# A two-layer decoder step: moved residual loads in layer 0's output product, and a moved turn of the first key tiles

**Trace summary.** The page is one execution under the profiler, slowest core; times in us unless marked ns, Lnnn a source line. Parts: engine busy times, 40 slices in busy tenths (PEclk is TensorE's granted clock), DMA queues, the critical chain, the costliest instruction groups (busy, mean ns, idle before and its releaser), DMA issues. The chain is left out here.

```text
span 1879.2 us, 34414 instructions
## 1 busy us (share of the span) xinstructions
PE 1764.7 (94%) x13824; PEld 1466.9 (78%) x13824; DVE 832.7 (44%) x1210; ACT 511.7 (27%) x985; POOL 625.9 (33%) x526
## 2 busy tenths in 40 slices
PE   5999999999999999889999999889999999999898
PEld 1999999999987776679999999846666666665586
DVE  2731613506435568642011001066666667666453
ACT  3310110101121222320000010145555555555411
POOL 2423223223348878522222223232122111112530
PEclk9999999999999999989999999999999999999999
DMA  9223323242166544325432345278888988987742
GB/s 342 89 78 119 95 96 103 84 146 77 39 214 218 187 136 146 108 74 133 119 95 72 106 156 165 82 253 307 312 308 317 320 312 315 317 309 256 272 127 75
DMA packets 202169, 332.66 MB, mean 177 GB/s; under 512 B 34977, under 2 KB 135994, under 8 KB 199651
## 3 DMA queue, kind: packets, MB, share of 16 engines
q1 hardware_dynamic: 172147, 288.24, 46.5%
q10 hardware_dynamic: 29864, 42.22, 6.4%
HBM read 285.95 MB, written 44.45 MB: 176 GB/s over the span
## 5 line engine op out<-in xcount | busy, mean ns | idle before, releaser
L100 PE MATMUL ps<-actH,w_hi_a 128*128 128x352 f32 x1656 | 362.7, 327 | 0.0
L86 POOL CAST w_hi_a<-w_raw_a 128x1024 fp32r<-128x1024 f32 (+1 forms) x129 | 137.4, 1065 | 674.9 <-PE ps L100 560.7
L100 PE MATMUL ps<-actH,w_lo_a 128*128 128x352 f32 x1656 | 357.4, 323 | 0.0
L100 PE MATMUL ps<-actL,w_hi_a 128*128 128x352 f32 x1656 | 357.0, 324 | 0.0
L88 POOL TENSOR_TENSOR w_lo_a<-w_raw_a,w_hi_a 128x1024 fp32r<-128x1024 f32 (+1 forms) x129 | 315.1, 2443 | 10.4
L100 PEld LDWEIGHTS ps<-actH,w_hi_a 128*128 128x128 f32 x1656 | 280.5, 189 | 13.6 <-issue 13.4
L100 PEld LDWEIGHTS ps<-actH,w_lo_a 128*128 128x128 f32 x1656 | 284.6, 188 | 0.0
L100 PEld LDWEIGHTS ps<-actL,w_hi_a 128*128 128x128 f32 x1656 | 281.9, 188 | 0.0
L2282 DVE COPY KT<-ps 128x512 f32<-128x512 f32 x128 | 88.3, 691 | 202.2 <-PE ps L1966 201.9
L1858 POOL TENSOR_SCALAR diag<-ident,rinv 128x128 f32<-128x128 f32 x128 | 75.8, 603 | 257.7 <-DVE rinv L2232 257.7
L1966 PE MATMUL ps<-ident,K 128*128 128x128 f32 x992 | 133.0, 279 | 29.6 <-issue 15.6
(11 more groups left out here) (248 smaller groups left out, 2299.2 us busy)
## 6 DMA issues: line engine op xcount, KB each, us to landing
V<-in_cache_v_dram SPq DMA_DIRECT2D x128, 512.0 KB, 5.4
K<-in_cache_k_dram SPq DMA_DIRECT2D x124, 512.0 KB, 6.2
w_raw_a<-in_a_out_w_dram SPq DMA_DIRECT2D x48, 512.0 KB, 3.6
ada<-in_ada_w_dram SPq DMA_DIRECT2D x16, 1024.0 KB, 7.1
w_raw_a<-in_a_in_w_dram SPq DMA_DIRECT2D x32, 512.0 KB, 5.9
g_d<-g ACTq DMA_DIRECT2D x16, 528.0 KB, 2.7
mov_t<-g_d SPq DMA_DIRECT2D x16, 528.0 KB, 4.7
ada<-in_ada_w_dram SPq DMA_DIRECT2D x16, 512.0 KB, 4.9
```

Of the source, the lines that this page charges most:

```text
L86: pool.tensor_copy(high, raw).then_inc(w["hi_ready"], 1)
L100: mm = pe.matmul(acc[:, c, 0:CH], wt[:, j % SPL, k, :], act[:, k0 + k, c * CH:(c + 1) * CH], start=first and k == 0 and s == 0, stop=last ...
```

**Old kernel.**

- median of 3 runs: 1879.55 us (1878.88 to 1881.53)
- profiled execution, own time: 1880.92 us
- its span in the trace: 1879.2 us
- TensorE busy: 1764.7 us, 94%
- VectorE busy: 832.7 us, 44%
- GpSimd busy: 625.9 us, 33%
- ScalarE busy: 511.7 us, 27%
- mean granted TensorE clock: 0.989 of full speed

**Reference program.**

```python
# 1024 prompt tokens and 8 x 4 sample tokens, width 1024, 16 heads of 64
def trunk(x, c, ...):
    for l in range(DEPTH):                                   # 2 layers
        shift, scale, gate = adaln(c, ada_w[l], ada_b[l])
        h = rmsnorm(x, pre_g[l]) * (1 + scale) + shift
        if l < N_A:
            out, hist = pool_mixer(h, ...)                   # ends in (mixed * silu(z)) @ out_w
        else:
            k_new, v_new, logf_new = shared_kv(x, kv_g, kv_w, f_b)
            ...
            qz = h @ b_in_w[j]                               # queries and gate branch
            ...                                              # attention, output product
        x = x + gate * rmsnorm(out, post_g[l])               # the residual is x

def shared_kv(x, kv_g, kv_w, f_b):
    kvf = rmsnorm(x, kv_g) @ kv_w
    k = kvf[..., :W_B]; v = kvf[..., W_B:2 * W_B]
    logf = log_sigmoid(kvf[..., 2 * W_B:] + f_b)             # 16 columns
```

**Patch.** In the output product, SyncE used to issue all three residual loads of a group together: ahead of the last weight tile in groups 1 and 2, behind it in group 0. Now the first tile's residual is issued behind the last weight tile, and the second and third behind the first and second weight tiles of what follows (the next group, or the next product). In the next product, TensorE used to wait for the second sample tile and turn the first key tile to rows, then make the forget product, then turn the second key tile. Now it makes the forget product first, then waits for the sample tile and turns both key tiles.

```diff
+                def residual_load(g, i):
+                    t = TOKEN_GROUPS[g][i]
+                    sp.dma_start(x_in[0:rows_of(t), i, :], x_p[:, t, :] if t < QB else x_s).then_inc(s_x[i], 16)
...
-                        if k == nk - (1 if g == 0 else 2):
+                        if g and k < 2:
+                            residual_load(g - 1, k + 1)
+                        if k == nk - 1:
                             if g == 0:
                                 sp.wait_ge(s_low, nk)
                             else:
                                 sp.wait_ge(normed.turned, g * KD)
-                            for i, t in enumerate(tiles):
-                                sp.dma_start(x_in[0:rows_of(t), i, :], x_p[:, t, :] if t < QB else x_s).then_inc(s_x[i], 16)
+                            residual_load(g, 0)
...
                     stream_weight(sp, w, N0 + j, jobs[N0 + j])
+                    if j < 2:
+                        residual_load(LAST, j + 1)
...
                 normed.pe_sample(pe, 1, x_in)
-                pe.wait_ge(normed.sampled, 2)
-
-                late = kinds[0]
+
+                late = []
                 for n, x in enumerate(kinds):
-                    if n == 1:
-                        pe.wait_ge(s_o, order[late] + 1)
-                        rows.pe(pe, turn[late], o[:, order[late] % 2])
-                        late = x
                     if n < 2:
+                        late.append(x)
                         continue
...
                     product(pe, w, N0 + n, KD, acc[n % 2], actH, actL, 0 if x[0] in "kvf" else KD)
-                    if late:
-                        pe.wait_ge(s_o, order[late] + 1)
-                        rows.pe(pe, turn[late], o[:, order[late] % 2])
-                    late = x if x[0] in "kv" else None
+                    if n == 2:
+                        pe.wait_ge(normed.sampled, 2)
+                    for x0 in late:
+                        pe.wait_ge(s_o, order[x0] + 1)
+                        rows.pe(pe, turn[x0], o[:, order[x0] % 2])
+                    late = [x] if x[0] in "kv" else []
```

**Outcome.** New time over old: 0.9921, so faster.

| | before | after |
|---|---|---|
| median, four runs each | 1879.22 us | 1866.3 us (1865.31 to 1869.76) |
| ratio after to before, 95% interval | | 0.9921 (0.9899 to 0.9943) |
| profiled execution, own time | 1880.92 us | 1866.55 us |
| its span in the trace | 1879.2 us | 1864.8 us |
| TensorE busy | 1764.7 us, 94% | 1762.7 us, 95% |

The kernel is faster by 12.9 us. The instructions are the same and TensorE is busy only 2 us less; most of what went is its idle time. Of the 14.4 us between the two profiled spans 2.2 us lie in attention, which the change doesn't touch; the medians have such differences in them too.

A forecast was written before the change was run, and what follows sets the result against it. TensorE, busy nearly all the span, was taken to bound the kernel. Loads 6.1 us plus turns 5.9 us make 12.0 us, so 1879.5 - 12.0 = 1867.5 us, between 1863.5 and 1872.5 us.

The forecast's parts named there:

- TensorE bounds this stretch: Whole kernel: TensorE is busy nearly all the span, so its idle gaps are kernel time and nothing else sets the end.
- The last weight tile lands 4 us sooner, and two waits go: Output product, groups 1 and 2: weight issued first lands 4 us sooner; TensorE's 3.00 and 2.26 us waits go, 5.3 us.
- The clock after the longer wait, 1.6 us: Output product, after the 3.00 us wait: granted clock of 0.81 over nine microseconds, put at another 1.6 us gained.
- A charge of 0.8 us for the loads between the next weight tiles: Output product: moved loads stand between the next group's first weight tiles, where GpSimd has little slack; minus about 0.8 us.
- The turns moved behind the forget product, 5.9 us: Next product's first tiles: forget product starts at 815.1 without the 4.49 us wait; 15.7 us instead of 21.6, gaining 5.9 us.
- it also escapes the slow stretch: Forget product, started earlier, avoids the stretch where 16 matmuls take 4.00 us at a clock of 0.53.
- The forecast's 11.6 us for 72 matmuls: Forget product at full clock: from 66 matmuls in 10.00 us, its 72 were put at 11.6 us.
- just in time: After the forget product and turns: the next weight, split by about 829, is ready just in time for the next product.
- The sum, 12.0 us: Both gaps together: 6.1 us from the loads and 5.9 us from the turns make 12.0 us saved.
- The way to the other side, residual loads each holding their tile back by 4.2 us: Four full loads between weight tiles make TensorE wait 16 us in all; about 1884 us; chance of slower 0.02.

**Why the prediction came true, and which terms were off.**

The main cause: TensorE lost two separate idle gaps on its own path (waits of 3.00 and 2.26 us for the last weight tiles of two groups, and one of 4.49 us for the second sample tile), with stretches of half clock behind them, and nothing behind them took the time back. From a common tile of the output product to attention's first matmul it took 612.5 us before and 600.5 us in the first profile after (598.9 us in a second), while the stretch from the second key turn to attention stayed at 381.5 to 381.6 us. Measured in whole, 1879.2 us became 1866.3 us.

**TensorE bounds this stretch.** Right. With the residual loads moved alone the kernel took 1874.6 us against 1881.4 us (ratio 0.9968), with the turns moved alone 1875.2 us (0.9964), with both the ratio is 0.9921: the parts add up. To attention's first matmul they gave 8.6 and 6.9 us, the whole change 12.0 and 13.6 us in two profiles; with the clock's cost taken out, by an estimate, 5.7 and 3.7 us against 9.3 and 9.2 us.

**The last weight tile lands 4 us sooner, and two waits go.** Right in what came of it. GpSimd could start to split it at 687.3 instead of 691.3 us, and TensorE's waits of 3.00 and 2.26 us at the last tiles of groups 1 and 2 disappeared. What paid was mostly the order: with all three loads together, but behind the last weight tile, the output product kept 6.0 of its 7.7 us. The prediction overlooked a part of the reason, though. Before, the weight's buffer was free at 682.6 us, but SyncE first waited until 683.6 us for TensorE's last turn, which guards the residual loads, then spent 1.3 us on issuing the three loads, and the weight, issued at 684.9 us, took 6.3 us to land; after, a weight issued ahead of them took 3.5 us. So 2.3 us of the delay were a late issue and 2.8 us the longer way behind 1.5 MB of loads. The change removed both, and no run has the one without the other against the kernel before. The Trainium skill, "DMA: Bandwidth & Descriptors", section "Queues, rings and completion order", says that an engine consumes the descriptors of a ring in order; by that rule loads issued first delay the tile issued last. The trace agrees for that part of the delay, with 6.3 against 3.5 us from issue to landing.

**The clock after the longer wait, 1.6 us.** Right. From its first turn of rows in group 1 to its first in group 2 TensorE took 4.7 us less, of which 3.0 us were the wait; the granted clock of 0.81 over nine microseconds became 1.00 in the same place. It had been at half for 3.4 us, which began only when TensorE had been back at work for 1.3 us.

**A charge of 0.8 us for the loads between the next weight tiles.** This term was wrong: no such cost showed. The prediction reasoned that GpSimd has little slack. But with one 512 KB load behind each weight no transfer held GpSimd up in the three tiles after group 1's last, and TensorE had no new wait there. Three loads in one go do cost: with them together the output product is 1.7 us longer. The output product thus gained 7.7 us where 6.1 us were forecast; 0.8 us of the difference is this charge. The rest is 0.5 us in group 0, 0.1 us in group 1 and 0.3 us in group 2. The 0.5 us is no more than scatter: from a common tile to the first turn, four profiles with the loads spread took 45.5 to 46.0 us and three with the loads together 45.7 to 46.0 us.

**The turns moved behind the forget product, 5.9 us.** Right about the wait; in size it depends on the execution. The forecast was 15.7 instead of 21.6 us from the end of the second turn of the sample rows to the next product; measured were 16.8 us in the first profile after and 15.3 us in three further profiles with the new order and the wait of 0.92 us ahead of that turn. The wait of 4.49 us went in every profile, and the two turns in a row took 3.6 us against about 4. The step "it also escapes the slow stretch" failed in the first profile, where the clock fell 1 us into the forget product for 3.4 us, so that it took 13.2 us, and held in the three others (forget product 11.7 us at full clock). Counted from the start of the next product's first tile, the turns gave 4.4 us in the first profile and 5.5 to 6.5 us in the others. Two of these profiles are of the same kernel, so the change alone doesn't decide it. The forecast's 11.6 us for 72 matmuls isn't the rate of the window that it quotes: 66 in 10.00 us would make 10.9 us, as that window also holds eight shorter matmuls of the turn; at the 0.49 us that three of the product's matmuls take at full clock, 72 take the 11.7 us measured. The next weight, put down as just in time, was split 2.8 us before TensorE needed it in the first profile and 1.3 us before in the second.

**The sum, 12.0 us.** It met the first profile exactly (12.0 us to attention's first matmul) because 1.6 us too little for the loads and 1.5 us too much for the turns cancelled. That agreement is luck. Without the slow stretch the gain to that point is 13.6 us. The whole time, with 12.9 us, holds attention's own scatter besides.

**The way to the other side, residual loads each holding their tile back by 4.2 us.** It didn't occur: that delay came from three loads and a wait ahead of one tile. In the changed kernel, with one load behind a tile (five full ones, counting the one in the next product), GpSimd's longest wait for a weight around the last tiles of groups 1 and 2 was 0.64 us, and TensorE didn't wait for it.

What stays open: attention took between 657.6 and 669.9 us in seven profiles although its program is the same. Its waits for cached keys came to 3.0 to 4.9 us, too little to account for it; the cause stays open. The scatter is larger than either part of the change, so the whole times show each part only with an interval of about 3 us either way. How the 4 us at the last weight tile divide between SyncE's wait and the loads in the queue wasn't tried by a run. What makes the clock fall behind a wait of 0.92 us in one execution and not in another wasn't settled either; with the wait filled it stayed full in the single profile, which three of four profiles with the wait and the new order did as well.

**What to carry to other kernels.**

Where loads share a queue with a stream that has only two buffers, put the load that is needed next first and the large ones with much time behind it, one between each two tiles. Look also at what the issuing engine waits for ahead of a load: everything behind that wait in program order waits too. Look for an engine that waits for something its next but one instruction doesn't need, and let that one go first. When a change is worth under 1%, measure it between two fixed points of the trace rather than by the whole time, and take a second profile before a clock effect is put down to the change.

**What the runs showed of the hardware.**

The granted clock can fall to half after little idle time, and it isn't reproducible. With the same instructions around it, a TensorE wait of 0.92 us ahead of the second turn of the sample rows, with light work on both sides, was followed by 3.4 us at half clock in one execution and by none in three. The long wait of 4.49 us, in the two profiles that have it, isn't clearly what brought the clock down either: it fell 1.1 and 1.5 us after the end of that same 0.92 us wait, when TensorE had stood still for only 0.4 and 0.8 us, and in the changed kernel's first profile 1.6 us after it, with TensorE at work. Windows of the kernel before, of the one with only the residual loads moved, and of the changed kernel (columns: length, busy us and instructions of TensorE, its weight loads, VectorE, ScalarE, GpSimd, then granted clock, DMA share, GB/s):

```profile
813.00:815.00 2.00, 1.08 (x12) 0.85 (x11) 2.00 (x6) 1.06 (x3) 0.00 (x0) 1.00 0.00 0
815.00:817.00 2.00, 0.11 (x2) 0.00 (x0) 1.77 (x6) 1.42 (x3) 0.00 (x0) 0.64 0.00 0
...
806.00:808.00 2.00, 0.70 (x9) 0.57 (x8) 2.00 (x7) 1.10 (x3) 0.00 (x0) 1.00 0.00 0
808.00:810.00 2.00, 0.00 (x0) 0.00 (x0) 1.77 (x10) 1.45 (x3) 0.00 (x0) 0.61 0.00 0
...
806.00:808.00 2.00, 1.08 (x11) 0.95 (x11) 2.00 (x7) 1.03 (x3) 0.00 (x0) 1.00 0.00 0
808.00:810.00 2.00, 2.00 (x11) 2.00 (x10) 1.77 (x9) 1.53 (x3) 0.00 (x0) 0.65 0.00 0
```

Behind the 4.49 us wait the half clock lasted about 6 us once and about 3 us another time, which moved one stretch by 1.1 us between two kernels that are the same there. In all seven profiles the clock also fell around the start of TensorE's wait of about 4 us for the first sample tile, from 0.6 us before it to 1.4 us into it, and stayed at half for 6.8 us in six of them and for 10.2 us in one. Behind the waits of 3.00 and 2.65 us at group 1's last tile it fell 1.3 and 0.9 us after TensorE was back at work; behind those of 2.26 and 2.28 us it stayed full. The Trainium skill, "TensorE: Matmul & The Clock Gate", section "Part 1: The HAM clock gate", says that the hardware which decides on the clock runs on its own time and isn't reset when a kernel starts, and that the number of slow matmuls at a kernel's start therefore varies from run to run. The two profiles of the changed kernel show the like in the middle of one, with 13.2 and 11.7 us for the same product.

Loads in front on the same queue lengthen a load's way. A 512 KB weight load landed 3.5 us after its issue with no load in front, 5.9 us after it behind three loads of 512 KB issued up to 3.5 us earlier, and 6.3 us after it where it was issued directly behind them.
